# RWKV recurrence in a decoder trunk: keeping the diagonal blocks of the decayed products from the projection stage

**Profiler page.** The page is one execution under the profiler, slowest core; times in us unless marked ns, Lnnn a source line. Parts: engine busy times, 40 slices in busy tenths (PEclk is TensorE's granted clock), DMA queues, the critical chain, the costliest instruction groups (busy, mean ns, idle before and its releaser), DMA issues. The chain is left out here.

```text
span 1934.1 us, 24573 instructions
## 1 busy us (share of the span) xinstructions
PE 1814.6 (94%) x10250; PEld 926.2 (48%) x10250; DVE 651.2 (34%) x1235; ACT 401.9 (21%) x773; POOL 167.8 (9%) x211
## 2 busy tenths in 40 slices
PE   8989999999999999998698999999999999999975
PEld 5435875455444443333353469544554444334422
DVE  7347547135411111110234575531462111111102
ACT  3121346144100000000112224531540000000001
POOL 3000000002100000000300000000040000000002
PEclk9999999999999999999899999999999999999997
DMA  9502103321999999999840110061069999999996
GB/s 370 201 1 44 23 10 130 131 88 54 411 426 427 426 428 429 428 427 427 327 183 0 33 23 13 9 260 72 17 243 406 427 427 427 427 429 427 428 428 237
DMA packets 87890, 489.48 MB, mean 253 GB/s; under 512 B 45358, under 2 KB 50222, under 8 KB 60144
## 3 DMA queue, kind: packets, MB, share of 16 engines
q1 hardware_dynamic: 80368, 471.25, 59.4%
q0 software_dynamic: 7344, 16.69, 2.4%
q10 hardware_dynamic: 80, 0.13, 0.0%
HBM read 464.29 MB, written 31.98 MB: 257 GB/s over the span
## 5 line engine op out<-in xcount | busy, mean ns | idle before, releaser
L2055 PE MATMUL bank<-ring,hT 128*64 128x512 f32 x2080 | 472.7, 597 | 37.9 <-DMA ring<-in_we 32.7
L2055 PEld LDWEIGHTS bank<-ring,hT 128*64 128x64 f32 x2080 | 141.6, 137 | 318.7 <-issue 248.5
L1030 PE MATMUL bank<-hT,ring 128*128 128x512 f32 (+1 forms) x576 | 251.6, 597 | 0.0
L2062 PE MATMUL bank<-ring,arena 128*64 128x512 f32 x1040 | 236.7, 597 | 11.2 <-DMA ring<-in_we 9.2
L1030 PEld LDWEIGHTS bank<-hT,ring 128*128 128x128 f32 (+1 forms) x576 | 108.8, 190 | 139.1 <-issue 137.8
L2040 PE MATMUL bank<-shift_in,arena 128*128 128x256 bf16 (+2 forms) x1632 | 171.0, 262 | 0.0
L2040 PEld LDWEIGHTS bank<-shift_in,arena 128*128 128x128 bf16 x1632 | 140.7, 98 | 62.8 <-issue 48.7
L2106 DVE TENSOR_TENSOR hT<-bank,colp 128x512 f32<-128x512 f32 (+1 forms) x68 | 45.5, 668 | 349.1 <-PE bank L2040 336.4
L2422 ACT ACTIVATE arena<-bank 128x256 f32<-128x256 f32 x65 | 24.9, 382 | 606.3 <-PE bank L2026 606.3
L2062 PEld LDWEIGHTS bank<-ring,arena 128*64 128x64 f32 x1040 | 70.9, 137 | 143.9 <-issue 126.4
L2072 POOL DMA_INDIRECT expert_rows<-arena,row_places x63 | 61.6, 978 | 855.5 <-DVE arena L2560 840.2
(11 more groups left out here) (471 smaller groups left out, 1973.1 us busy)
## 6 DMA issues: line engine op xcount, KB each, us to landing
ring<-in_we SPq DMA_DIRECT2D x195, 2048.0 KB, 23.0
ring<-in_w_in SPq DMA_DIRECT2D x6, 2048.0 KB, 19.8
expert_rows<-ring SPq DMA_DIRECT2D x1, 8448.0 KB, 25.8
ring<-in_w_out SPq DMA_DIRECT2D x4, 2048.0 KB, 9.5
ring<-in_wm SPq DMA_DIRECT2D x2, 2048.0 KB, 8.2
ring<-in_w_in SPq DMA_DIRECT2D x2, 1920.0 KB, 16.4
ring<-in_w_in SPq DMA_DIRECT2D x2, 1664.0 KB, 27.6
ring<-in_w_in SPq DMA_DIRECT2D x2, 1152.0 KB, 29.5
```

What stands on the lines that cost most here:

```text
L1030: last = nc.tensor.matmul(B[n % 4][0:w, :], ins_units[unit][:, k, u0:u0 + w], hT[:, k, :], start=k == 0, stop=k == KD - 1)
L2055: last = nc.tensor.matmul(bank[CAP * j:CAP * j + CAP, :], x[:, k, :], up_w(u, j, k), start=k == 0, stop=k == KD - 1)
L2062: last = nc.tensor.matmul(bank[CAP * half:CAP * half + CAP, :], hid[u][:, m, :], down_w(slot, m, half), start=m == 0, stop=m == HM - 1)
```

**Timings so far.**

- time, median of 3 runs: 1935.88 us (1935.4 to 1936.94)
- the profiled execution's own time: 1935.83 us
- its span in the profile: 1934.1 us
- TensorE (PE) busy: 1814.6 us, 94% of the span
- VectorE (DVE) busy: 651.2 us, 34%
- ScalarE (ACT) busy: 401.9 us, 21%
- GpSimd (POOL) busy: 167.8 us, 9%
- mean granted TensorE clock: 0.989 of full speed

**Computes.**

```python
def rwkv7_scan(r, w, k, v, a_, b_):
    B, S, H, N = r.shape
    def step(state, inp):
        r_t, w_t, k_t, v_t, a_t, b_t = inp
        sa = jnp.einsum('bhvk,bhk->bhv', state, a_t)
        state = (state * w_t[:, :, None, :] + sa[..., None] * b_t[:, :, None, :]
                 + v_t[..., None] * k_t[:, :, None, :])
        return state, jnp.einsum('bhvk,bhk->bhv', state, r_t)
    init = jnp.zeros((B, H, N, N), jnp.float32)
    ...

def rwkv7_mixer(p, ...):
    ...
    y = rwkv7_scan(r, decay, k, v, -kk, kk * a)
    ...

def reference(x, ...):
    for l in range(DEPTH):
        h = rms_norm(x, norm_mix_g[l])
        proj = h @ w_in[l]
        ...
        o_r = rwkv7_mixer(token_shift(p_r, shift_mu[l]), ...)
        o_m = mla_mixer(p_m, ...)
        o_g = gmlp_mixer(p_g, ...)
        x = x + jnp.concatenate([o_r, o_m, o_g], axis=-1) @ w_out[l]
        ...
        x = x + memory_cross_attention(h, ...)
        ...
        x = x + hierarchical_moe(h, ...)
    return x
```

**Change tried.**

`a_half` gets a buffer of its own (`ahead`, 8 KB in each partition) and stays valid through the recurrent stage. There the A product is computed only for its lower left 64x64 block; ScalarE copies only that block; and the first level takes its weights from `a_half`. The scratch for descriptors of GpSimd's own DMAs is set to 4096 bytes.

```diff
+        ahead = sb("ahead", [P, 2048])
...
-            a_half = ring_view(3, 2048, 2048).rearrange("p (m j) -> p m j", j=64)
+            a_half = ahead[:, 0:2048].rearrange("p (m j) -> p m j", j=64)
...
                                 for e in range(2):
                                     rows = slice(64 * e, 64 * e + 64)
-                                    last = nc.tensor.matmul(B[6 * s + e][:, c * P:(c + 1) * P], AT[rows, c, tok],
-                                                            BT[rows, c, tok], start=True, stop=True)
+                                    last = nc.tensor.matmul(B[6 * s + e][64:128, c * 64:(c + 1) * 64],
+                                                            AT[rows, c, n * P + 64:(n + 1) * P],
+                                                            BT[rows, c, n * P:n * P + 64], start=True, stop=True)
...
-                                                            big[q // 2][R, 4 * (q % 2) + i, 0, R],
+                                                            a_half[R, RH * (n0 + q // 2) + 4 * (q % 2) + i, :],
                                                             XUc[R, 4 * q + i, 32:64], start=True, stop=True)
...
-                                eng.activation(big[s].rearrange("p (c two) m t -> p two c m t", two=2)[:, e, :, 0, :],
-                                               four(B[6 * s + e][:, :]), ACT.Copy).then_inc(s_am, 1)
+                                below = big[s].rearrange("p (c two) m t -> p two c m t", two=2)[64:128, e, :, 0, 0:64]
+                                eng.activation(below, four(B[6 * s + e][64:128, 0:256]), ACT.Copy).then_inc(s_am, 1)
...
-    nc = _bacc.Bacc("TRN2", target_bir_lowering=False, num_devices=1)
+    nc = _bacc.Bacc("TRN2", target_bir_lowering=False, num_devices=1, dynamic_dma_scratch_size=4096)
```

**Forecast.** It took VectorE's masking to pace the recurrent stage's products, so of 3.5 us of TensorE savings only the first and perhaps last pairs count: 0.4 to 0.9 us less in all, giving 1935.3 us, between 1933.4 and 1936.9.

**After the run.** New time over old: 1.0017, so close to no change.

The changed kernel took 1939.97 us, the kernel before 1936.94 us in the same comparison (medians of 19 runs each): a ratio of 1.0017 with a 95% interval of 1.0011 to 1.0023, so it is slower by 2.1 to 4.5 us. The profiled execution took 1939.71 us, with a span of 1938.0 us.

A forecast was written before the change was run, and what follows sets the result against it.

The forecast's parts named there:

- With half as many moving columns I estimate 0.11 us: Recurrent stage: a pair's two A matmuls hold TensorE 0.11 us instead of 0.22 us, 3.5 us of work over 32 pairs.
- Between the first and the last product it only lengthens the wait for VectorE.: Recurrent stage: TensorE's saved time there only adds waiting, since VectorE masks as much as before, 1.03 us a pair.
- 0.4 to 0.9 us gained at the first and last pairs of each half: First pair, perhaps last, stays on the path: 0.11 to 0.22 us for each of four halves.
- The copies free nothing that anyone waits for, and the first level of the inverse reads as much from another place.: ScalarE's two copies, 1.09 us, end before the transposes needing their banks; first level reads equally many weights: no gain.
- The smaller descriptor scratch as the strongest way to a slower kernel: Rival: 16 GpSimd gathers of expert rows each wait for the previous to drain, adding 15.7 us: 1951 us; slower, chance 0.05.
- the time would stay within 0.2%: Whole kernel: a change of under 0.2% either way, given chance 0.89.

**Why the prediction was wrong.**

**The main cause.** The A product (A times B, of which the change computes only the lower left block) has 64x64 weights in the changed kernel. In TensorE's order it stands between the masked products, the three other products of each head that VectorE masks, which have 64x128 weights. For each pair of heads TensorE goes to the other shape and back; such an excursion, with its two small products, takes 0.46 to 0.47 us, where the whole A product fitted in at 0.22 us. TensorE's time for a pair of heads rose from 0.89 us to 1.13 us, past VectorE's 1.03 us for masking it. A half (the products of two chunks in one layer) has eight pairs, so it loses eight times 0.10 us, and four halves lose 3.20 us by the traces; the medians differ by 3.0 us. With the whole 64x128 product put back and all else of the change kept, the kernel took 1936.3 us, a ratio of 0.9997 (0.9989 to 1.0006) to the kernel before; with 64 moving columns but 64x128 weights it took 1935.86 us; with the two A products of a pair set apart, so two excursions for each pair, it took 1954.3 us. In TensorE's time one excursion for a pair came to 0.47 us and two to 0.92 us, with the same products. Fewer excursions did not give a faster kernel here: with the A products of four pairs together the kernel took 1940.34 us, because VectorE then got its first product 0.39 us later and stood idle for 0.46 us once in a half.

In the rows the excursion is seen in the weight loads. Within one shape, a load starts about 0.11 us ahead of its matmul, under the matmuls before it (203.19 and 203.30 in the changed kernel). Behind a change of shape, load and matmul start together (202.75 and 202.75), as they also do where TensorE resumes after a wait (205.59 and 205.59 in the kernel before, behind a wait of 0.16 us); and the load for the other shape waits until the matmuls before it are nearly at their end (it starts at 203.61, where by the profile they end at 203.69). The Trainium skill's "TensorEngine Tiling (Array Packing)", under Tiling Modes, says that changing the tiling mode, not just the tile, drains TensorE; this trace agrees, with 0.46 to 0.47 us for the way there and back and the products between. The weights' width and the output's half of the partitions (64 to 127) changed together here; no run parts the two.

**"With half as many moving columns I estimate 0.11 us" for a pair's two A matmuls, instead of 0.22 us.** This is the step that failed. It priced a product by its columns and put the change of its weights' shape at nothing, without a reason; a pair measured 0.47 us. The products themselves are close to the estimate: with eight of them in a row, each further pair took 0.11 us. From these two numbers, an estimate of what the change of shape costs is 0.36 us of the 0.47 us. Nor were the columns what set the time: with the 64x128 shape kept, weight loads started 0.22 to 0.23 us apart with 64 columns as with 128, and TensorE's time for a pair stayed at 0.89 to 0.90 us.

**"Between the first and the last product it only lengthens the wait for VectorE."** It was right that VectorE set the pace before, 1.03 us for a pair. But the slack behind that reading was small: TensorE's own time was 0.89 us, so 0.14 us were left, and 0.24 us were added. TensorE's small wait of 0.16 us at every second pair was the sign that TensorE was nearly the limit itself; the prediction took the slack as room for a gain and not as the distance to a loss.

**0.4 to 0.9 us gained at the first and last pairs of each half.** Not there: with the shape kept and the columns halved the halves took 8.20, 8.28, 8.20 and 8.27 us, against 8.20, 8.28, 8.20 and 8.28 us before.

**The copies free nothing that anyone waits for, and the first level of the inverse reads as much from another place.** Right: ScalarE's two copies went from 1.09 to 0.65 us, and no half became shorter by them in the kernel that had the whole product back; from the end of one half to the start of the next in its layer, before and after take 29.80 to 29.81 us.

**The smaller descriptor scratch as the strongest way to a slower kernel.** Wrong rival: with the scratch at 4096 bytes and the whole A product put back, the kernel took 1936.3 us, a ratio of 0.9997. What slowed the kernel was a change of shape that the diff shows in its slices: the weights are 64 tokens, `n * P + 64:(n + 1) * P`, in place of the 128 of `tok`. A like price stood in the trace of the kernel before, where TensorE goes from the masked products to the transposes' 128x128 weights: 0.43 us from load to load (209.02 to 209.45) instead of 0.22 us.

**The size of the effect.** That the time would stay within 0.2% came out by luck: the ratio is 1.0017, and its interval reaches 1.0023. The direction and the range, 1933.4 to 1936.9 us, were wrong; the measured time was 1939.97 us.

**What to carry to other kernels.**

Before cutting a small product out of a larger one, compare the weights' shape with that of the products before and after it in TensorE's order: here one product or a pair of another shape between two others cost 0.46 to 0.47 us, twice what the larger product had cost. Look in the trace of the kernel before for a place where the shape changes already, and read the price there. Fewer moving columns with the shape kept won nothing, because the weight loads already started at a fixed distance; smaller weights were cheap only in a row of their own shape (0.11 us for a pair). Where one engine waits only a little for another (0.16 us in every second step), read the difference of their steps as the margin that an addition may not exceed.

**What the runs showed of the hardware.**

- The change of shape appears as busy time: matmul busy time in the four halves rose from 32.9 to 36.2 us, and no row of the A product or of the masked products names a wait between them. It is found in the distance between starts (0.42 us instead of 0.22 us), not in an idle column.
- The same distance stands where TensorE goes from 64x128 weights to the transposes' 128x128 ones: 0.43 us.
- A single 64x64 float32 product and a pair of them between 64x128 products take the same 0.25 to 0.27 us until the next load; eight together take 0.61 us.
- Two float32 products with 64x128 weights took 0.22 to 0.23 us from load to load with 64 moving columns and with 128.
